# Chunk 11 of a gated MLP: plain fp32 products against three split products

## What was changed

The gate and up products of chunk 11 move to the split form, and the rows are split one chunk earlier, behind the up product of chunk 10. The gate product of chunk 11 is issued after a down quantum of chunks 4 to 7 and no longer before it; the gate product of chunk 12 now follows the up product of chunk 11 directly. The down products stay as they were.

```diff
+GSPLIT = 11
...
 def add_product(kind, f):
     ORDER.append(ff_block(kind, f))
-    if f < FSPLIT:
+    if f < GSPLIT:
         SKIPPED.append(len(ORDER) - 1)
-    QUANTA.append((kind, f, 0, KC if f < FSPLIT else 3 * KC, len(ORDER) - 1))
+    QUANTA.append((kind, f, 0, KC if f < GSPLIT else 3 * KC, len(ORDER) - 1))
...
-    if f in (0, FSPLIT) or not (1 if f < FSPLIT else 1):
+    if f in (0, GSPLIT):
         add_product("g", f)
     add_product("u", f)
-    if (1 if f < FSPLIT else 1) and f + 1 not in (FSPLIT, FC):
+    if f + 1 not in (GSPLIT, FC):
         add_product("g", f + 1)
     add_downs(f)
...
-X_HI_AT = START[Q_OF["u", FSPLIT - 1, 0]]
-FIRST_SPLIT = QUANTA[Q_OF["g", FSPLIT, 0]][4]
-X_LO_AT = min(DONE[Q_OF["u", FSPLIT - 1, 0]] + 1, START[Q_OF["g", FSPLIT, 0]])
+X_HI_AT = START[Q_OF["u", GSPLIT - 1, 0]]
+FIRST_SPLIT = QUANTA[Q_OF["g", GSPLIT, 0]][4]
+X_LO_AT = min(DONE[Q_OF["u", GSPLIT - 1, 0]] + 1, START[Q_OF["g", GSPLIT, 0]])
...
-            if (kind, f) == ("g", FSPLIT) and t == 0:
+            if (kind, f) == ("g", GSPLIT) and t == 0:
                 pe.wait_ge(xs_lo, k + 1)
...
-            elif kind in ("g", "u") and f >= FSPLIT:
+            elif kind in ("g", "u") and f >= GSPLIT:
                 cols = slice(0, NA)
                 w, x = three(t, s % 3, (xl_a[:, k], xh_a[:, k]), k)
...
             if place == X_LO_AT:
-                dve.wait_ge(dense_mm, Q_OF["u", FSPLIT - 1, 0] + 1)
+                dve.wait_ge(dense_mm, Q_OF["u", GSPLIT - 1, 0] + 1)
                 for k in range(KC):
                     dve.wait_ge(xs_hi, k + 1)
                     nc.vector.tensor_tensor(xh_a[:, k], x_a[:, k], xl_a[:, k].bitcast(f32), ALU.subtract).then_inc(xs_lo, 1)
```

## The computation

```python
xn2 = rmsnorm(h, W['norm_ffn'][i])
g_conv, new_ffn = causal_dwconv(ffn_buf, xn2 @ W['w_gate'][i], W['conv_ffn'][i])
h = h + (jax.nn.silu(g_conv) * (xn2 @ W['w_up'][i])) @ W['w_down'][i]
```

## The kernel as it stood

| what | value |
|---|---|
| median of three runs | 1650.15 us |
| the profiled execution | 1643.38 us (span 1641.7 us) |
| TensorE matmul busy | 1563.1 us, 95% |
| VectorE busy | 1214.4 us, 74% |
| ScalarE busy | 756.9 us, 46% |
| plain gate and up matmuls of the first part | 384 records for 192 products, 403.3 to 715.3 us |
| split gate and up matmuls of the MLP's chunks 12 to 21 | from 743.90 us on |
| granted TensorE clock, 700 to 716, 716 to 730, 730 to 744 us | 0.89, 0.83, 0.92 |
| granted TensorE clock, 744 to 970 us | 1.00 |

### Its profile

How to read it: one execution, slowest core, us unless ns; L and a number is a source line. 1 busy time by engine, 2 the same in 40 slices (tenths; PEclk the granted TensorE clock), 3 DMA queues, 4 the chain that set the end, 5 groups by cost and what they waited for, 6 DMA issues and landing times. The chain is left out here.

```text
span 1641.7 us, 26221 instructions
## 1 busy us (share of the span) xinstructions
PE 1563.1 (95%) x9097; PEld 1326.4 (81%) x9097; DVE 1214.4 (74%) x2466; ACT 756.9 (46%) x1436; POOL 402.1 (24%) x563
## 2 busy tenths in 40 slices
PE   8989999998899999989999999898999999999996
PEld 5978998874445556557788889888999999999996
DVE  6676855378788988888766466887777777777766
ACT  3444443355366675566344434443333333333453
POOL 0000000032333432463442010014444333333000
PEclk9999999999999999989999999999999999999998
DMA  6431222242434433223322242312222222221223
GB/s 223 127 102 52 66 84 74 70 158 84 136 109 129 148 124 108 84 66 120 97 90 86 71 161 78 116 59 80 72 84 88 81 79 78 78 78 52 85 66 119
DMA packets 54291, 158.57 MB, mean 97 GB/s; under 512 B 9824, under 2 KB 16480, under 8 KB 54160
## 3 DMA queue, kind: packets, MB, share of 16 engines
q1 hardware_dynamic: 39296, 121.37, 22.6%
q0 software_dynamic: 14864, 35.53, 7.0%
HBM read 147.10 MB, written 9.76 MB: 96 GB/s over the span
## 5 line engine op out<-in xcount | busy, mean ns | idle before, releaser
L2577 PE MATMUL ps<-X_hi,W_hi 128*128 128x336 f32 x616 | 197.2, 320 | 7.8 <-DVE W_lo L2543 3.3
L2577 PE MATMUL ps<-X_lo,W_hi 128*128 128x336 f32 x616 | 196.7, 319 | 0.0
L2577 PE MATMUL ps<-X_hi,W_lo 128*128 128x336 f32 x616 | 195.7, 318 | 0.0
L655 DVE TENSOR_TENSOR wl<-wr,wh 128x1024 fp32r<-128x1024 f32 x106 | 129.5, 1222 | 79.6 <-ACT wh L648 79.3
L648 ACT ACTIVATE wh<-wr 128x1024 fp32r<-128x1024 f32 x106 | 112.0, 1056 | 151.7 <-DMA wr<-in_weights 101.3
L960 PE MATMUL ps<-x_a,wr 128*128 128x384 f32 x384 | 145.5, 510 | 1.0 <-DVE H L1091 1.0
L960 PE MATMUL ps<-xh_a,wh 128*128 128x384 f32 x368 | 126.6, 344 | 3.2 <-ACT Z L1006 2.7
L1520 ACT ACTIVATE act_junk<-SC,tk_b 128x640 bf16<-128x640 uint16 (+1 forms) x124 | 108.9, 878 | 40.4 <-DVE tk_b L1502 37.7
L960 PE MATMUL ps<-xl_a,wh 128*128 128x384 f32 x368 | 125.7, 342 | 0.4 <-DVE H L1091 0.4
L2577 PEld LDWEIGHTS ps<-X_hi,W_hi 128*128 128x128 f32 x616 | 116.8, 190 | 9.5 <-DVE W_lo L2543 8.4
L2577 PEld LDWEIGHTS ps<-X_hi,W_lo 128*128 128x128 f32 x616 | 117.1, 190 | 0.0
(11 more groups left out here) (484 smaller groups left out, 4160.5 us busy)
## 6 DMA issues: line engine op xcount, KB each, us to landing
wr<-in_weights SPq DMA_DIRECT2D x167, 512.0 KB, 3.6
wup<-in_weights SPq DMA_DIRECT2D x22, 512.0 KB, 3.6
wgate<-in_weights SPq DMA_DIRECT2D x22, 512.0 KB, 4.5
pages<-in_d_pages POOLq DMA_DIRECT2D x64, 128.0 KB, 2.4
values<-in_d_pages POOLq DMA_DIRECT2D x64, 128.0 KB, 2.4
pages<-in_c_pages POOLq DMA_DIRECT2D x128, 32.0 KB, 2.1
H<-in_xT SPq DMA_DIRECT2D x8, 336.0 KB, 7.7
H<-in_xT POOLq DMA_DIRECT2D x8, 336.0 KB, 4.9
```

The source lines that it names most:

```text
L655: nc.vector.tensor_tensor(wl[:, slot], wr[:, slot], wh[:, slot].bitcast(f32), ALU.subtract).then_inc(w_lo, 1)
L2577: last = nc.tensor.matmul(product_bank(f, i), w, x, start=first and k == 0 and t == 0, stop=k == KC // 2 - 1 and t == 2, skip_group_check= ...
```

## On the chip

New time over old: 1.0124, so slower.

The changed kernel took 1667.07 us in the median of four runs (1664.31 to 1668.16), against 1649.08 us for the kernel before in the same comparison: a ratio of 1.0124, 95% interval 1.0100 to 1.0147. That is 18 us slower by the medians, and about 20 us by the ratio.

A forecast was written before the change was run, and what follows sets the result against it. TensorE's list was taken to bound the kernel where the change acts; 2 us of products plus about 1 to 2 us of stall and clock, 3 to 4 us off 1650, gave 1646 us, 8 in 10 between 1637 and 1655 us.

The forecast's parts named there:

- 2.1 us less work for TensorE: In chunk 11: 16 split products at 0.52 us, not 0.65 us, take 2.1 us from TensorE's list.
- Two more weight splits, no effect on the end: Added 2 x 1.06 us on ScalarE and 2 x 1.22 us on VectorE; neither was to set the end.
- The 2.95 us stall behind the rows' split goes, and 1 to 3 us come back at chunk 11's gate: TensorE's 2.95 us idle, behind VectorE's 3.94 us rows' split, should go; 1 to 3 us return before chunk 11's gate.
- The low clock around that stall rises: Around the 2.95 us stall, the granted clock of 0.83 should rise; no separate time given.
- The places of all later work shift by under 1% of the list, worth a few microseconds either way: All work issued later moves by under 1% of the list, a few microseconds faster or slower.
- The slower side named: Chunk 11's gate waits behind VectorE's search and softmax; with lower clock, 10 us more, 1660 us; slower by over 0.5%: 0.10.

## Review

### Why the prediction was wrong

The forecast was 1646 us, no change within 0.5%; the kernel took 1667.07 us. The main cause of the loss is not the split products of chunk 11 themselves but what their new order and weight do to the list of other work, at two places. First, the gate product of chunk 12 is issued 13 places earlier, so that its first convolution tap comes due behind a 10.51 us power operation on GpSimd; VectorE waits 8.94 us for the tap, and TensorE 9.37 us for an add that stands behind it. Second, the smaller weight of the split products moves the start of one later down quantum by one place, ahead of the sample attention's products; it waits 2.48 us for a PSUM bank, and from 873 to 890 us TensorE runs at half its full clock. With the power operation issued four places later the ratio to the kernel before went from 1.0124 to 1.0066 (1.0042 to 1.0090); with three matmuls of that quantum put back behind the sample attention's products as well, it went to 1.0010 (0.9994 to 1.0025). Each place is worth about 9 us (0.0058 and 0.0056 of 1645 us), near 19 of the 20 us; by the intervals, an estimate, each of the two figures can be off by some 5 us.

The traces give losses of this size at both places. At the first, the same work of TensorE took 22.68 us in the changed kernel (732.37 to 755.05 us) and 12.09 us with the power operation later (735.92 to 748.01 us), a difference of 10.6 us. At the second, it took 20.72 us in the changed kernel (868.35 to 889.07 us) and 10.57 us with the three matmuls put back (856.71 to 867.28 us), a difference of 10.2 us.

Point by point:

- **2.1 us less work for TensorE** (0.13 us for each of 16 products): the rate held, one split product from 717.10 to 717.63 us, 0.53 us. But no run shows a gain: with both places repaired, by the later power operation and by weighing the split products of chunk 11 in the table as the plain ones were, the ratio was 1.0010 (0.9991 to 1.0030), an interval too wide to show 2.1 us.
- **Two more weight splits, no effect on the end**: they came, at 1.06 and 1.22 us each, and with the two places repaired the time of the kernel before is back, so they and the earlier split of the rows cost nothing that the runs can see.
- **The 2.95 us stall behind the rows' split goes, and 1 to 3 us come back at chunk 11's gate**: at chunk 11's gate the wait was 0.74 us. With both places repaired by the later power operation and the old weight, it was 4.74 us, ended by an add that stood behind the rows' split; so a stall of the kind forecast exists, and there it was larger than forecast. The changed kernel waited 2.48 us for ScalarE at 687.18 us as well, where the kernel before waited 0.46 us; the kernel with the power operation later and the three matmuls put back still has that wait of 2.48 us, and its ratio was 1.0010, so it is no large part of the loss. The rows' split no longer stands ahead of the add that the down products of chunks 8 to 11 wait for. But the stall there was forecast to go, and 9.37 us stood in its place, for another reason.
- **The low clock around that stall rises**: it did not. In the four stretches of 20 us from 680 to 760 us the granted clock was 1.00, 0.91, 0.83 and 1.00 before the change, and 0.83, 0.83, 0.91 and 0.83 with it.
- **"The places of all later work shift by under 1% of the list, worth a few microseconds either way"**: this is the step that failed. The shift is as small as was said, at most one place for the later quanta; its price has nothing to do with its size. One place put three matmuls on the other side of the sample attention's products, and cost about 9 us. And chunk 12's gate moved by 13 places, which the forecast did not follow beyond TensorE: GpSimd's 10.60 us operation was to be read in the trace before, 22 us ahead of the tap at 753.61 us that the new order was to pull forward.
- **The slower side named**, with 1660 us: chunk 11's gate behind VectorE, and the clock low behind it. The kind of chain was right: TensorE waits for VectorE's list, and the clock falls. The places were not. At the first VectorE was not busy but idle, waiting for GpSimd; at the second its search scan of 2.28 us stood ahead of the add, but for a down product and not for chunk 11's gate.

Of the clock, the traces show this much: after the wait of 9.37 us, six plain records took 3.89 us, where eight at full clock took 2.75 us soon after; and the granted clock was 0.65 from 870 to 880 us and 0.50 from 880 to 890 us, at and behind the second wait. The Trainium skill, "TensorE: Matmul & The Clock Gate", section "Part 1: The HAM clock gate (the "warmup" mystery)", says that the throttled state is the default and activity releases it; this trace agrees, with 3.89 us for six records just behind the wait of 9.37 us.

GpSimd and VectorE did not pass the operation that blocked them: the tap began at 739.95 us, right behind the power operation and two page loads, and the add at 742.54 us right behind the convolution. The Trainium skill, "Perfetto Trace Analysis", section "Tensor Engine Instruction (MATMUL, LD_WEIGHTS)", states it as strict first-in, first-out order for both; this trace agrees, with VectorE idle for 8.94 us while an add that TensorE needed stood next but one.

Left open: why the low clock lasted some 17 us behind the second wait in the changed kernel, under 4 us behind the same wait (2.50 us) with the power operation later, where the sample attention's pairs of matmuls were back at 1.04 us from 867.27 us on, and did not show at all behind the same wait (2.48 us) with chunk 12's gate product put back to its old position, where those pairs took 1.04 us at once. Against the 10.57 us without the wait, the second place cost 10.2, 4.5 and 3.0 us in these three traces. So the wait itself is worth about 2.5 to 3 us, and what the clock adds differs from run to run. Each trace is one execution, the last one the fastest of its kernel's six (1652.95 to 1662.47 us); how the 9 us of the timed runs are divided between the wait and the clock is not shown.

### What to carry to other kernels

Where the work of one stage is dealt out between the items of another by a table of weights, a change of one weight or of one product's position moves the deadlines of every engine that serves it. Follow each moved product through its evacuation, its next steps and the engine that does each, and look in the trace before for long operations that stand in those engines' lists at the new place. When a local gain comes out as a loss, give the old positions back one at a time, first to all the later work and then to the one piece that waits.

### What the runs showed that was not expected

A power operation on 128x64 fp32 values took 10.51 us on GpSimd, against 1.27 us for a multiplication by a scalar on 128x384 in the same trace: eight times as long for a sixth of the elements. The same kind of operation on 128x4 values took 2.15 us.

Three matmuls, moved by one place, were worth about 9 us: with the power operation already later, putting them back took the ratio to the kernel before from 1.0066 to 1.0010, in two comparisons whose intervals do not meet.
